# A mixer stage reordered on five engines of a hybrid trunk kernel

## The edit

The units come in the order af, qi, bq, kh, aq, af2, ag, ai, out (before: af, qi, kh, bq, af2, aq, ai, ag, out), and most PSUM banks are given out anew. The reciprocal norm of the 528 slots as a row in every partition is no longer a reciprocal on 128 x 528 numbers: it is taken on 128 x 5, put on a diagonal and spread by a product with ones. The absolute values of the gates go to ScalarE. The addition before the cumulative sum is part of the scan. VectorE multiplies the decayed keys and the output gate in GpSimd's place. GpSimd makes three low parts of the mixer, not four. On VectorE the masked logits and probabilities stand between the levels. TensorE turns the probabilities and multiplies them with the values before the recurrence's output, and the rows of `w_out` are exchanged so that the attention half is multiplied first.

```diff
-U_QI, U_KH, U_BQ, U_AF2, U_AQ, U_AI, U_AG, U_OUT = (U_AF + n for n in (1, 3, 5, 7, 8, 10, 12, 14))
-ROUNDS = 3, 3, 4, 2, 1, 1, 1, 1, 0, 0, 0, 0
+U_QI, U_BQ, U_KH, U_AQ, U_AF2, U_AG, U_AI, U_OUT = (U_AF + n for n in (1, 3, 5, 7, 9, 10, 12, 14))
+ROUNDS = 2, 3, 5
...
-    return U_AI <= n < U_OUT or n in U_FFN
+    return n in (U_AG, U_AI, U_AI + 1) or n in U_FFN
...
             for name, count in (("out_early", 32), ("k_t_mm", 1), ("q_t_mm", 1), ("qa_t_mm", 1), ("idx_mm", IDX_HEADS),
-                                ("q_done", 1), ("ai_evac", TILES), ("q_summed", 1)):
+                                ("q_done", 1), ("q_summed", 1)):
...
-            sync.wait_ge(s["kd_done"], HEADS)
+            sync.wait_ge(s["kd_done"], 2)
...
+            act.wait_ge(s["rn_mm"], 1)
+            a.activation(split(rnorm), pair(6), ACT.Copy).then_inc(s["rn_evac"], 1)
...
+            def gates_abs(p):
+
+                act.wait_ge(s["z_evac"], 2 * p + 2)
+                if p == 0:
+                    act.wait_ge(s["rtok_mm"], 1)
+                link(a.activation(two_heads(p), zf[:, 2 * p:2 * p + 2], ACT.Abs))
...
-            low_part(dve, v, U_QI + 1)
-            dve.wait_ge(s["root_done"], 3)
-            v.reciprocal(rnorm, rnorm)
+            dve.wait_ge(s["root_done"], 2)
             v.reciprocal(win_rn[0:WIN], win_root[0:WIN])
             link(v.reciprocal(x_rn, x_root))
+            for t in range(TILES):
+                last = v.tensor_scalar(diag[:, t], ident[:], x_rn[:, t:t + 1], None, ALU.mult)
+            last.then_inc(s["diag_done"], 1)
+            low_part(dve, v, U_QI + 1)
             dve.wait_ge(mix_a_in, 16)
-            v.tensor_tensor(v_rn, x_rn, in_a["v_mask"], ALU.mult)
-            v.tensor_scalar(win_half[0:WIN], win_rn[0:WIN], IDX_HEADS ** -0.5, None, ALU.mult).then_inc(s["rn_done"], 1)
-            dve.wait_ge(s["rn_done"], 2)
+            v.tensor_tensor(v_rn, x_rn, in_a["v_mask"], ALU.mult).then_inc(s["tok_rn_done"], 1)
+            v.tensor_scalar(win_half[0:WIN], win_rn[0:WIN], IDX_HEADS ** -0.5, None, ALU.mult).then_inc(s["tok_rn_done"], 1)
+            dve.wait_ge(s["rn_evac"], 1)
...
-            def gates_abs(p):
-                hs = slice(2 * p, 2 * p + 2)
-                dve.wait_ge(s["rtok_mm"], 1)
-                dve.wait_ge(s["z_evac"], 2 * p + 2)
-                v.scalar_tensor_tensor(gate_e[:, hs], zf[:, hs], -1.0, zf[:, hs], ALU.mult, ALU.max).then_inc(s["abs_done"], 1)
...
-                link(v.tensor_tensor(zf[:, hs], zf[:, hs], gate_e[:, hs], ALU.add))
                 for h in (2 * p, 2 * p + 1):
                     for t in reversed(range(TILES)):
-                        seg = zf[:, h, t * TILE:t * TILE + ROWS[t]]
-                        last = v.tensor_tensor_scan(seg, ones[:, 0:ROWS[t]], seg, 0.0, ALU.mult, ALU.add)
+                        cols = slice(t * TILE, t * TILE + ROWS[t])
+                        last = v.tensor_tensor_scan(zf[:, h, cols], zf[:, h, cols], gate_e[:, h, cols], 0.0, ALU.add, ALU.add)
...
+            def decayed_keys(p):
+                dve.wait_ge(s["kde_done"], p + 1)
+                dve.wait_ge(s["ka_done"], 2 * p + 2)
+                hs = slice(2 * p, 2 * p + 2)
+                v.tensor_tensor(kd[:, hs], kd[:, hs], ka[:, hs], ALU.mult).then_inc(s["kd_done"], 1)
...
-            low_part(dve, v, U_AQ)
-
-            dve.wait_ge(s["kq_rooted"], 1)
+            low_part(dve, v, U_AF2)
...
+            low_part(dve, v, U_AG + 1)
+            top_rounds(ROUNDS[1])
             gates_sig(1)
-            top_rounds(next(rounds))
+            top_rounds(ROUNDS[2])
             gates_sum(1)
...
+            top_rounds(1)
+            level(0)
             dve.wait_ge(s["eq_done"], 1)
             v.tensor_tensor(q_decayed, q_exp, qa_t[:, :, WIN_IN_TILE:P], ALU.mult).then_inc(s["qs_done"], 1)
-            level(0)
+            top_rounds(1)
             level(1)
-            for i in range(2, len(LEVELS)):
-                top_rounds(next(rounds))
-                level(i)
-                collect(i - 2)
-            for i in range(len(LEVELS) - 2, len(LEVELS) + 1):
-                top_rounds(next(rounds))
-                collect(i)
-            assert sum(ROUNDS) == TOP_ROUNDS
-
+            top_rounds(1)
+            level(2)
+            collect(0)
+            top_rounds(3)
+            assert sum(ROUNDS) + 6 == TOP_ROUNDS
+            decayed_keys(1)
+            dve.wait_ge(s["ag_evac"], 1)
+            v.tensor_tensor(ag_tok[0:WIN], ag_tok[0:WIN], in_b["o_gain"][0:WIN], ALU.mult).then_inc(s["og_done"], 1)
...
+            masked(0)
+            level(3)
+            collect(1)
+            masked(1)
+            level(4)
+            collect(2)
+            masked(2)
+            level(5)
+            collect(3)
+            masked(3)
+            level(6)
+            collect(4)
+            probabilities(0)
+            probabilities(1)
+            collect(5)
+            probabilities(2)
+            collect(6)
+            probabilities(3)
+            collect(7)
             low_part(dve, v, U_OUT)
-
+            low_part(dve, v, U_OUT + 1)
...
-            for n in range(U_AI, U_AG):
-                low_part(pool, g, n)
+            pool.wait_ge(s["score_done"], IDX_HEADS)
+            low_part(pool, g, U_AG)
+            low_part(pool, g, U_AI)
+            pool.wait_ge(s["gate_ls"], 2)
+            low_part(pool, g, U_AI + 1)
...
-            for h in range(HEADS):
-                pool.wait_ge(s["kde_done"], h + 1)
-                g.tensor_tensor(kd[:, h], kd[:, h], ka[:, h], ALU.mult).then_inc(s["kd_done"], 1)
-            pool.wait_ge(s["ag_evac"], 1)
-            g.tensor_tensor(ag_tok[0:WIN], ag_tok[0:WIN], in_b["o_gain"][0:WIN], ALU.mult).then_inc(s["og_done"], 1)
...
+            pe.wait_ge(s["diag_done"], 1)
+            for half, t0, t1 in ((0, 0, 100), (0, 100, 200), (0, 200, HALF), (1, HALF, 300), (1, 300, 400), (1, 400, SLOTS)):
+                t = min(t0 // TILE, TILES - 1)
+                last = mm(ps[:, 6 + half, t0 - half * HALF:t1 - half * HALF], ones[:], diag[:, t, t0 - t * TILE:t1 - t * TILE],
+                          start=True, stop=True)
+            last.then_inc(s["rn_mm"], 1)
+            row_units(U_QI, [(QI_BANK, WIN)], [window])
...
-            row_units(U_QI, [(2, WIN)], [window])
-            pe.wait_ge(s["z_evac"], 2)
-            row_units(U_KH, [(KH_BANKS[t], ROWS[t]) for t in range(TILES)], tiles)
+            pe.wait_ge(s["root_done"], 2)
+            row_units(U_BQ, [(BQ_BANK, WIN)], [window])
...
+            pairs(0)
+            pairs(1)
+            logits(0)
+            logits(1)
+            pairs(2)
+            kd_turned(0)
+            kd_turned(1)
+            pairs(3)
+            logits(2)
+            kd_turned(2)
+            pairs(4)
+            logits(3)
+            kd_turned(3)
+            pairs(5)
+            kd_turned(4)
+            pairs(6)
...
+            pairs(7)
...
+            pe.wait_ge(s["p_done"], HEADS)
+            for c, (k0, kw, _) in enumerate(KEY_CHUNKS):
+                if c >= len(P_BANKS):
+                    pe.wait_ge(s["p_evac"], c - len(P_BANKS) + 1)
+                for h in range(HEADS):
+                    last = transpose(ps[0:kw, P_BANKS[c % len(P_BANKS)], h * WIN:(h + 1) * WIN], probs[0:WIN, h, k0:k0 + kw],
+                                     ident[0:WIN, 0:WIN])
+                last.then_inc(s["p_mm"], 1)
+            pe.wait_ge(s["level_done"], len(LEVELS) + 1)
+            for c, (_, kw, t) in enumerate(KEY_CHUNKS):
+                pe.wait_ge(s["p_evac"], c + 1)
+                last = mm(ps[:, PV_BANK, 0:HEADS * WIN], vb[0:kw, t], probs_t[0:kw, c], start=(c == 0),
+                          stop=(c == len(KEY_CHUNKS) - 1))
+            last.then_inc(s["pv_mm"], 1)
...
+                if i == 2:
+                    pe.wait_ge(s["oa_done"], 1)
+                    for h in range(HEADS):
+                        last = transpose(ps[:, OA_BANK, h * WIN:(h + 1) * WIN], oa_tok[0:WIN, h * DH:(h + 1) * DH],
+                                         ident[0:WIN, 0:WIN])
+                    last.then_inc(s["oa_mm"], 1)
+                pe.wait_ge(s["oa_low" if i >= 2 else "ob_low"], 1)
```

More of the change, by code:

```diff
@@ L379, in _ @@
             sync.dma_start(lb_in, d["lb_logits"]).then_inc(const_in, 16)
-            for n in range(2, U_KH):
+            for n in range(2, U_BQ):
                 load(n)
@@ L384, in _ @@
             sync.dma_start(mix_a, d["mix_a"]).then_inc(mix_a_in, 16)
-            load(U_KH)
+            for n in range(U_BQ, U_KH + 1):
+                load(n)
             sync.dma_start(mix_b, d["mix_b"]).then_inc(mix_b_in, 16)
@@ L545, in key_exp @@
                 link(a.activation(two_heads(p), two_heads(p), ACT.Exp, scale=-1.0))
+                for h in (2 * p, 2 * p + 1):
+                    a.activation(ka[:, h], ka[:, h], ACT.Exp, scale=-1.0, bias=ln_free[:, h:h + 1]).then_inc(s["ka_done"], 1)
```

(140 more changed lines are left out.)

300 lines of the change are left out of this document (141 added, 159 removed).

## What the kernel has to compute

```python
u = rms_norm(x, norm_mix[0]); z = u @ w_in            # aq af ai ag bq bk bv bqi bki bw
# gated recurrence, 4 heads
log_f = logaddexp(log(lb), log1p(-lb) + log_sigmoid(af)); ka = (1 - lb) * sigmoid(-af)
b = cumsum(log_f, time); decay = exp(b_t - b_s)
oa = (silu(aq) * exp(b)) @ state + ((silu(aq) @ ka.T) * decay) @ ai
state = exp(b_last) * state + (ka * exp(b_last - b)).T @ ai
oa = rms_norm(oa) * o_gain * sigmoid(ag)
# indexed attention, 4 heads
q, k = rope(rms_norm(bq)), rope(rms_norm(bk)); qi, ki = rope(bqi), rope(bki)
score = sum_h relu(qi_h @ ki.T / 8) * bw_h; keep = top_k(score, 128)
ob = softmax(where(keep, q @ k.T / sqrt(128), -inf)) @ bv
x = x + concat(oa, ob) @ w_out
```

## The kernel as it stood

| what | number |
|---|---|
| time, median of 3 runs | 923.18 us (921.87 to 923.44) |
| time of the profiled execution | 920.29 us |
| its span, slowest core (7) | 918.5 us |
| median span and granted clock, cores 0-3, cores 4-7 | 909.1 us at 0.932, 917.0 us at 0.919 |
| busy in the span: PE, DVE, ACT, POOL | 95%, 61%, 49%, 6% |
| 330-420 us (first FFN, its end): PE busy, granted clock | 89.33 of 90.00 us, 1.00 |
| 420-440 us: PE busy, DVE busy, clock | 17.90, 13.38 of 20.00 us, 0.91 |
| 470-480 us: PE busy, DVE busy, clock | 5.22, 9.76 of 10.00 us, 0.87 |
| 480-490 us: PE busy, DVE busy, clock | 6.30, 9.58 of 10.00 us, 0.62 |
| 510-520 us: PE busy, DVE busy, clock | 6.99, 9.93 of 10.00 us, 0.92 |
| 520-530 us: PE busy, DVE busy, clock | 6.32, 9.79 of 10.00 us, 0.84 |
| 550-560 us: PE busy, DVE busy, clock | 7.19, 4.58 of 10.00 us, 0.66 |
| 560-600 us: PE busy, clock, DMA share, rate | 37.78 of 40.00 us, 0.89, 1.00, 330 GB/s |
| 600-640 us: PE busy, clock, DMA share, rate | 40.00 of 40.00 us, 0.81, 1.00, 344 GB/s |

### Its profile

How to read it: one execution, slowest core, us unless ns; L and a number is a source line. 1 busy time by engine, 2 the same in 40 slices (tenths; PEclk the granted TensorE clock), 3 DMA queues, 4 the chain that set the end, 5 groups by cost and what they waited for, 6 DMA issues and landing times.

```text
span 918.5 us, 12689 instructions; the slowest of 8 cores (905.4 to 918.5 us)
## 1 busy us (share of the span) xinstructions
PE 869.5 (95%) x5362; PEld 738.9 (80%) x5362; DVE 556.4 (61%) x599; ACT 450.3 (49%) x492; POOL 56.9 (6%) x40
## 2 busy tenths in 40 slices
PE   6999999999999999998969788999999999899995
PEld 6999999999999999997768575666666666666663
DVE  4654444444443243426799983787767788668784
ACT  6424222222222221236538765766667666576672
POOL 0000000000000010110012821000010000100000
PEclk8999999999999999999988987888878888798898
DMA  8322222222112222245341449999999999959900
GB/s 243 126 98 92 93 92 93 92 92 93 64 64 95 96 95 94 80 135 203 111 151 46 126 138 325 339 344 346 330 345 345 346 329 345 341 194 324 326 1 13
DMA packets 26284, 165.40 MB, mean 180 GB/s; under 512 B 3693, under 2 KB 4589, under 8 KB 8948
## 3 DMA queue, kind: packets, MB, share of 16 engines
q1 hardware_dynamic: 25652, 163.55, 52.3%
q10 hardware_dynamic: 576, 1.05, 0.5%
HBM read 163.20 MB, written 1.39 MB: 179 GB/s over the span
## 4 chain that ended last, share of the span: by engine, by line
PE 86%; DVE 9%; ACT 2%; DMA 1%; issue 1%; DVEq 0%; SPq 0%; ACTq 0%
PE ps L1209 43%; PE ps L1228 25%; PE ps L1465 12%; DVE mixer L895 1%; DVE w_low L346 1%; DVE smalls L894 1%; DMA resid<-in_x 1%; PE ps L1272 1%; PE ps L1554 1%; PE ps L1506 1%; PE ps L1487 1%; DVE mixer L889 1%; DVE mixer L888 0%; DVE mixer L821 0%; PE ps L1439 0%
## 5 line engine op out<-in xcount | busy, mean ns | idle before, releaser
L346 DVE TENSOR_TENSOR w_low<-raw,w_high 128x2048 fp32r<-128x2048 f32 (+3 forms) x71 | 150.1, 2114 | 89.8 <-ACT w_high L451 47.4
L451 ACT ACTIVATE w_high<-raw 128x2048 fp32r<-128x2048 f32 (+3 forms) x76 | 133.5, 1758 | 124.3 <-PE ps L1209 52.9
L451 ACT ACTIVATE w_high<-raw_more 128x2048 fp32r<-128x2048 f32 x78 | 149.8, 1920 | 75.5 <-PE ps L1228 29.9
L346 DVE TENSOR_TENSOR w_low<-raw_more,w_high 128x2048 fp32r<-128x2048 f32 x76 | 173.6, 2286 | 17.3 <-ACT w_high L451 16.2
L1209 PE MATMUL ps<-x_high,w_high 128*128 128x264 f32 x736 | 149.7, 285 | 0.0
L1209 PE MATMUL ps<-x_low,w_high 128*128 128x264 f32 x736 | 149.4, 284 | 0.0
L1228 PE MATMUL ps<-w_high,tok_high 128*90 128x512 f32 x264 | 115.0, 436 | 0.7 <-DVE tok_low L1078 0.7
L1209 PEld LDWEIGHTS ps<-x_low,w_high 128*128 128x128 f32 x736 | 114.4, 189 | 0.0
L1228 PE MATMUL ps<-w_high,tok_low 128*90 128x512 f32 x264 | 113.5, 430 | 0.0
L1209 PEld LDWEIGHTS ps<-x_high,w_high 128*128 128x128 f32 x736 | 113.2, 188 | 0.1
L1209 PE MATMUL ps<-x_high,w_low 128*128 128x264 f32 x768 | 97.7, 285 | 0.0
(11 more groups left out here) (259 smaller groups left out, 1132.2 us busy)
## 6 DMA issues: line engine op xcount, KB each, us to landing
raw_more<-in_w_up SPq DMA_DIRECT2D x52, 1024.0 KB, 16.0
raw<-in_w_up SPq DMA_DIRECT2D x35, 1024.0 KB, 6.2
raw_more<-in_w_dn SPq DMA_DIRECT2D x26, 1024.0 KB, 15.1
raw<-in_w_dn SPq DMA_DIRECT2D x16, 704.0 KB, 4.9
raw<-in_w_dn SPq DMA_DIRECT2D x7, 1024.0 KB, 15.2
raw<-in_w_out SPq DMA_DIRECT2D x4, 1024.0 KB, 5.9
tail<-in_pool_in SPq DMA_DIRECT2D x1, 2816.5 KB, 22.9
resid<-in_x SPq DMA_DIRECT2D x4, 528.0 KB, 12.7
```

The costliest lines, as they stand in the source:

```text
L346: ops.tensor_tensor(w_low[:, n % 2, 0:w], raw(n), w_high[:, n % 2, 0:w], ALU.subtract) \
L451: a.activation(w_high[:, n % 2, 0:unit_width(n)], raw(n), ACT.Copy).then_inc(high_done, 1)
```

## A guess before measuring

In the mixer no engine is full: PE waits at the head, VectorE's chain bounds the middle, little overlaps at the end. Gains of 6, 3 and 8 us make 17, less 5: 923.2 - 12 = 911 us, range 902 to 919.

## Measured

Change in run time: -1.4%.

| | before | changed |
|---|---|---|
| time, median | 923.31 us (921.87 to 924.9, 4 runs) | 910.33 us (908.48 to 963.34, 4 runs) |
| ratio | | 0.986, 95% interval 0.9821 to 0.9899 |
| profiled execution, its span, slowest core | 920.29, 918.5 us (core 7) | 911.08, 909.0 us (core 0) |
| median span and clock, cores 0-3 | 909.1 us at 0.932 | 907.5 us at 0.923 |
| median span and clock, cores 4-7 | 917.0 us at 0.919 | 900.2 us at 0.937 |

What follows compares the result with a forecast made beforehand.

Steps and rivals of the forecast that it cites:

- Step 1: Mixer's head: PE gets two units needing no norm while the norm is made on five columns; 6 of 8.5 us gained.
- Step 2: Mixer's middle: VectorE loses additions, absolute values and the queries' rotation, gains low part, decayed keys and gate; 3 us net.
- Step 3: Mixer's end: probabilities are made between the levels and the attention half goes first; 8 of 29 us gained.
- Step 4: Deduction: 5 us given back for a lower granted clock behind the mixer and tightly laid waits that seldom all meet.
- The rival: First FFN behind the mixer: later loads wait for the last level, PE waits for weights; 927 us; slower given 0.08.

## Looking back

### Why the prediction was right, and where its terms were off

The time forecast was 911 us, and 910.33 us was measured. The sum was 17 us of mixer less 5 us given back, 12 us. The mixer in fact became 9.4 us shorter from the token sums on, the first matmuls that sum the squares per token (163.6 to 154.2 us, median of the cores) and 0.9 us shorter ahead of them, 10.3 us in all, and nothing was given back behind it. The other 2.7 of the measured 13 us are not found in any stage: the two profiled executions are only 9.2 us apart, and the times of either kernel scatter by up to 3 us. So the total was met with several terms off, and that it was met to within 1 us is luck.

**The main cause.** The mixer is shorter, and two parts of the change carry that: the new order of the end (probabilities between the levels, the attention half of the output product first), and the lighter gates (absolute values on ScalarE, addition inside the scan). With this order of the end put back the mixer took 160.1 us, 5.9 more; with the gates alone put back, 161.05 us, 6.9 more; with both, 168.15 us, 14 more, and the kernel was 0.5% slower than before (ratio 1.0051, interval 1.0032 to 1.007). The rest of the change costs 3.65 us net from the same starting point (168.15 - 163.6 - 0.9). In it is one collision of VectorE with GpSimd, an operation that runs long because GpSimd started one just before it; with that one taken away the changed kernel's mixer fell by 3.9 us.

These are prices inside the changed kernel, and how far they hold for the step from before to after is open. 3.55 us of the gates' 6.9 are a collision that their passes met only when they were put back there; in the kernel before each took 1.26 us. That kernel paid for other collisions on VectorE's chain instead, on core 7 about 3.5 us at the rotation of the queries, 3.3 us at a product of the levels (3.69 us, its sibling 0.41) and 1.1 us at the decayed queries (1.65 us, 0.53 in the changed kernel). All three are gone in the changed kernel, where GpSimd's low parts run at other times. No run put those back, so their share of the gain is not shown.

**Step 1, the head: 6 us because PE gets two units that need no norm while the norm is made on five columns.** The wait left as forecast: 11.2 us of PE behind the first copies before, no such wait now. But the five columns were not needed for it. With square root and reciprocal over 528 columns put back, 3.45 us of reciprocal among them, the mixer took 153.25 us against 154.2, which is 154.15 with the 0.9 us of column sums that the old norm makes ahead of the measured stretch. Two more units of matmuls ahead of the first need cover the old norm too.

**Step 2, the middle: 3 us net.** From the first scores to the first pairs it fell from 58.45 to 49.0 us, while the head grew by 3.45 us through the unit aq, which moved into it. (The head runs from the token sums to the indexer's first scores, the middle from there to the first pair products of the levels.) Head and middle together gave 6.0 us, 6.9 with the column sums, where 9 had been forecast. The gates were sized by their four passes of 1.26 us, and putting them back costs 6.9 us. Back on VectorE, one pass took 4.81 us; GpSimd had started a subtraction of 3.71 us 0.02 us before it. The step went wrong where it counted 3.75 us as the cost of the queries' rotation and took it out of the chain. That operation, on 90 x 128 numbers, began at 473.41 us, 0.14 us behind one of GpSimd that lasted 3.73 us; its sibling of the same shape took 0.29 us. So 3.5 us of the 3.75 went with GpSimd's operation and not with the rotation. When the rotation moved, the delay struck the next victim: five products for the keys' gain took 5.77 us in place of 1.4. With GpSimd's low part held back until the keys were done, and nothing else changed, they took 1.41 us and the mixer 150.3 us.

The Trainium skill, page "SBUF — State Buffer", section "SBUF: two separate sides", calls the port pair that VectorE and GpSimd share "an exclusive lock, not a bandwidth split", taken for a whole instruction by the one that starts first, where VectorE's operation has two inputs in SBUF and GpSimd's reads SBUF. By that rule, the trace agrees: 4.81 us is close to 3.71 + 1.26, and the rounds of the top-128, with one tensor input, keep their 0.77 and 0.75 us beside GpSimd.

**Step 3, the end: 8 of 29 us.** The mechanism held, the size was too large. From the first pairs to the FFN 61.7 us became 58.3, 3.4 less, and with the old order of the probabilities and of the two halves put back the mixer was 5.9 us longer. With only the recurrence half first it was 160.1 us: 6.2 us of squares, table load, root, products, transposes and copies that nothing covers. The difference between 5.9 and 3.4 points to what moved into the stretch: PE now waits 4.9 us for the decayed keys, a product of 1.26 us that VectorE makes behind three rounds of the top-128 and GpSimd made before. That this wait explains the difference is read from the trace; the product was not put back on GpSimd alone.

**Step 4, 5 us given back, for a falling clock behind the mixer and for waits that would not all meet.** Behind the mixer this did not happen. From the mixer's end to the end of the span the slowest core takes 344 us in both kernels. From 560 to 600 us the granted clock read 0.85 where it had been 0.89, with 38.26 us of PE busy for 37.78, but the first 14 us of that stretch still belonged to the mixer before, and 5 us in the changed kernel. The missing 6.7 of the 17 us were lost inside the mixer, where one collision alone cost 3.9. The error of one term covered that of another.

**The rival: later loads starve PE, 927 us.** It did not come. The loads do wait for the last level behind the probabilities, but from 560 to 640 us the DMA engines move 342 and 343 GB/s, where they moved 330 and 344, PE is busy for 78.3 of 80 us, and no wait of PE behind the mixer ends with a DMA.

### What to carry to other kernels

An operation of VectorE that is much longer than its siblings of the same shape was here a bill from GpSimd: look for what GpSimd ran at that time, and do not count on removing it by moving the victim. When a producer is slow, ask whether its consumer can be given other work first; here the order of units did what a cheaper reciprocal was written for. And when an order is undone to price it, undo the whole order: with two of its edits undone the mixer was 12.45 us longer, with TensorE's and ScalarE's order undone as well 5.9 us.

### What the runs showed of the hardware that was not expected

An engine can be held up by another with which it exchanges nothing at that moment, for nearly the length of the other's instruction, and the profile books the time as busy and not as waiting: with GpSimd's operation of 4.67 us beside them, five products of VectorE took 5.77 us where they took 1.41 us without it. And in the cumulative sum, the addition of a tensor in place of a product with ones cost nothing: 358 ns for a scan with the addition and 358 ns without it.
